# Two program parts joined into one, and a new order of VectorE's work in the mixing stage

**Profile.** The page is one execution under the profiler, slowest core; times in us unless marked ns, Lnnn a source line. Parts: engine busy times, 40 slices in busy tenths (PEclk is TensorE's granted clock), DMA queues, the critical chain, the costliest instruction groups (busy, mean ns, idle before and its releaser), DMA issues. The chain is left out here.

```text
span 2755.4 us, 29224 instructions
## 1 busy us (share of the span) xinstructions
PE 2523.6 (92%) x10970; PEld 1870.7 (68%) x10970; DVE 1833.0 (67%) x2580; ACT 1377.8 (50%) x1896; POOL 107.1 (4%) x52
## 2 busy tenths in 40 slices
PE   5998779978978999999999999999979999997989
PEld 3443335557856777777777777777767978775667
DVE  5347854655557888888888888888874265626563
ACT  3432232432334666666666676666754352315672
POOL 0000000000010000000000000000140000000000
PEclk8989988988989999999999999999989999999999
DMA  7210010154437999999999999999982333222220
GB/s 242 92 61 0 8 54 23 39 185 146 143 134 275 359 358 359 363 361 362 353 360 364 357 358 361 361 354 366 402 343 78 108 107 92 77 92 84 64 75 31
DMA packets 197124, 575.44 MB, mean 209 GB/s; under 512 B 14792, under 2 KB 114248, under 8 KB 161712
## 3 DMA queue, kind: packets, MB, share of 16 engines
q1 hardware_dynamic: 176720, 516.55, 51.1%
q10 hardware_dynamic: 13344, 31.77, 3.0%
q0 software_dynamic: 6912, 25.17, 2.8%
HBM read 552.99 MB, written 20.47 MB: 208 GB/s over the span
## 5 line engine op out<-in xcount | busy, mean ns | idle before, releaser
L1976 DVE TENSOR_TENSOR rounded_ring<-ring,rounded 128x1024 fp32r<-128x1024 f32 x448 | 522.2, 1219 | 27.7 <-ACT rounded L1970 23.6
L1867 PE MATMUL bank<-rounded 128*128 128x512 f32 x1408 | 456.6, 406 | 2.9 <-ACT rounded L1970 2.9
L1970 ACT ACTIVATE rounded<-ring 128x1024 fp32r<-128x1024 f32 x448 | 438.9, 1061 | 2.6 <-DMA ring<-in_w_dn 2.2
L1869 PE MATMUL bank<-rounded 128*128 128x512 f32 x1408 | 436.5, 391 | 0.0
L1867 PEld LDWEIGHTS bank<-rounded 128*128 128x128 f32 x1408 | 261.2, 189 | 78.8 <-issue 19.3
L1869 PEld LDWEIGHTS bank<-rounded 128*128 128x128 f32 x1408 | 265.6, 189 | 57.3
L1976 DVE TENSOR_TENSOR rounded_end<-work,rounded 128x1024 fp32r<-128x1024 f32 x256 | 296.1, 1217 | 2.9 <-ACT rounded L1970 2.9
L1872 PE MATMUL bank<-rounded_ring,rounded 128*128 128x512 f32 x896 | 278.3, 392 | 4.4 <-DVE rounded_ring L1976 4.4
L1970 ACT ACTIVATE rounded<-work 128x1024 fp32r<-128x1024 f32 x256 | 250.2, 1059 | 6.9 <-DMA work<-in_w_dn 6.8
L139 PE MATMUL bank<-h_hi,w_hi 128*128 128x512 f32 x512 | 210.4, 411 | 14.7 <-DVE h_lo L2703 9.2
L2668 DVE TENSOR_TENSOR w_lo<-ring,w_hi 128x1024 fp32r<-128x1024 f32 x100 | 117.9, 1221 | 142.8 <-ACT w_hi L2659 142.7
(11 more groups left out here) (411 smaller groups left out, 4042.6 us busy)
## 6 DMA issues: line engine op xcount, KB each, us to landing
ring<-in_w_gu SPq DMA_DIRECT2D x192, 1024.0 KB, 6.8
work<-in_w_gu SPq DMA_DIRECT2D x64, 1024.0 KB, 5.6
work<-in_w_dn SPq DMA_DIRECT2D x64, 1024.0 KB, 6.9
ring<-in_w_dn SPq DMA_DIRECT2D x64, 1024.0 KB, 7.1
ring<-in_a_w_in SPq DMA_DIRECT2D x24, 1024.0 KB, 5.2
ring<-in_w_in SPq DMA_DIRECT2D x20, 1024.0 KB, 5.3
work<-in_w_ada SPq DMA_DIRECT2D x18, 1024.0 KB, 5.2
expert_rows<-work ACTq DMA_DIRECT2D x31, 512.0 KB, 6.2
```

Source lines behind the costliest of these rows:

```text
L1867: pe.matmul(bank[:, :], lo, w_hi[:, n * 512:(n + 1) * 512], start=first, stop=False)
L1869: pe.matmul(bank[:, :], hi, w_hi[:, n * 512:(n + 1) * 512], start=False, stop=False)
L1970: act.activation(e_w_hi[h % E_HALVES], w, ACT.Copy).then_inc(S["e_hi"], 1)
L1976: dve.tensor_tensor(w_lo, w, e_w_hi[h % E_HALVES].bitcast(F32), ALU.subtract).then_inc(S["e_lo"], 1)
```

**Timings so far.**

| | before |
|---|---|
| median of 3 runs | 2758.44 us (2755.74 to 2760.52) |
| profiled execution, its own time | 2757.16 us |
| its span in the trace | 2755.4 us |
| TensorE (PE) busy | 2523.6 us, 92% |
| VectorE (DVE) busy | 1833.0 us, 67% |
| ScalarE (ACT) busy | 1377.8 us, 50% |
| GpSimd (POOL) busy | 107.1 us, 4% |
| mean granted TensorE clock | 0.956 |

**Task.**

```python
def first_block(x, c, ...):
    cond = jax.nn.silu(c)
    mod = cond @ w_ada[l] + b_ada[l]
    sh_m, sc_m, g_m, sh_f, sc_f, g_f = jnp.split(mod[:, None, :], 6, axis=-1)
    ...
    y_attn = _dsa_attention(...) @ w_attn_o[l]
    y_ssd = _mamba2_ssd(...) @ w_ssm_o[l]      # gated by silu(z), group-wise RMS norm inside
    g_attn, g_ssd = jnp.split(gate_logits, 2, axis=-1)
    mixed = jax.nn.sigmoid(g_attn) * y_attn + jax.nn.sigmoid(g_ssd) * y_ssd
    x = x + g_m * (mixed @ w_out[l])
    h = _rms(x, norm_ffn[l]) * (1.0 + sc_f) + sh_f
    x = x + g_f * _moe(h, ...)
    return x

def reference(...):
    return second_block(first_block(...), ...)
```

**Change tried.** One block of engine programs takes the place of the two. Each engine loads the overflow count into a register of its own in the third expert's turn (`e == 2`) and branches by itself after the experts; a meeting of the five engines stands only inside the branch. TensorE gets explicit waits for the last rows of the experts at the start of the second block. In the mixing, the `w_ada` multiply-adds are spread by a table (`ADA_STEPS`), the weight pieces are queued in the new order of use, and the two halves of the sum have a buffer each. The squares, the norm and the split of the state-space branch move one step later, and the remainder of the branch is formed in one run between steps 3 and 4.

```diff
+        ADA_STEPS = [((), (), (0,)), ((), (1,), (2,)), ((), (3,), (4,)), ((), (5,), (6,)), ((), (7,), (8,)),
+                     ((9,), (10,), (11,)), ((), (12,), (13,)), ((14,), (15,), ())]
+        for j in range(2):
+            plan_gate(j)
+            plan_branch(j)
+        plan_ada(1, 0)
         for j in range(8):
-            for i in (2 * j, 2 * j + 1):
+            for i in ADA_STEPS[j][1] if ADA_STEPS[j][0] else ():
                 plan_ada(1 + i // DK, i % DK)
-            plan_pair(j + 2)
+            plan_gate(j + 2)
+            for i in ADA_STEPS[j][2] if j else ():
+                plan_ada(1 + i // DK, i % DK)
+            plan_branch(j + 2)
+            for i in (ADA_STEPS[j + 1][0] or ADA_STEPS[j + 1][1]) if j < 7 else ():
+                plan_ada(1 + i // DK, i % DK)
...
-                dve.wait_ge(S["mod_mm"], DK + block - 1)
...
-        ada = xs_tok.rearrange(FLAT)[:, 0:2048]
+        ada_sums = [xs_tok.rearrange(FLAT)[:, 0:2048], oT.rearrange(FLAT)]
...
         def pe_mix(pe):
-                if j == 1:
+                if j == 2:
                     for g in range(SG):
...
-                if j == 3:
-                    pe_modulation(pe, 1, ada)
-            pe_modulation(pe, 2, ada)
+                if j == 4:
+                    pe_modulation(pe, 1, ada_sums[0])
+            pe_modulation(pe, 2, ada_sums[1])
...
         def act_mix(act):
-                if j == 0:
+                if j == 1:
                     for tile in range(DK):
                         act.wait_ge(S["yz"], tile + 1)
                         act_square(act, SQ["ssd"] + tile, yT[:, tile, :])
-                if j in (1, 2):
-                    act_rsqrt(act, RS["ssd"] + j - 1)
                 if j in (2, 3):
+                    act_rsqrt(act, RS["ssd"] + j - 2)
...
         def dve_mix(dve):
             for j in range(8):
                 gv = gate_buf[j % 2]
+                if j == 4:
+                    dve_branch_lower(dve, 4, DK)
                 if j:
                     dve_mix_lower(dve, 2 * j + 1)
-                else:
-                    dve_later_ada(dve, 0)
+                dve_later_ada(dve, ADA_STEPS[j][0])
                 dve_mix_lower(dve, 2 * j + 2)
-                dve_later_ada(dve, 2 * j + 1)
+                dve_later_ada(dve, ADA_STEPS[j][1])
...
-                if j < 7:
-                    dve_later_ada(dve, 2 * j + 2)
-                if j == 0:
+                dve_later_ada(dve, ADA_STEPS[j][2])
+                if j == 1:
                     for n in range(DK):
                         dve_branch_squares(dve, n)
-                if j in (1, 2):
-                    g = j - 1
+                if j in (2, 3):
+                    g = j - 2
                     dve.wait_ge(*y_total.at(g + 1))
                     y = dve_rsqrt(dve, RS["ssd"] + g, SQ["ssd"] + DK, psum[2 + g][:, :], 512, EPS)
...
-                if j in (2, 3):
-                    for tile in range(4 * (j - 2), 4 * (j - 2) + 4):
-                        dve.wait_ge(*y_up.at(tile + 1))
-                        dve.tensor_tensor(yT_lo[:, tile, :], ...)
+                if j == 3:
+                    dve_branch_lower(dve, 0, 4)
...
         def act_router_load(act):
-            act.wait_ge(S["mix"], 16)
+            act.wait_ge(S["mod_mm"], DK + 2)
...
+        def overflow(engine):
+            engine.wait_ge(S["b_w_raw"], 1)
+            return engine.value_load(over_i[0:1, 0:1], min_val=0, max_val=1)
...
         def pe_experts(pe):
             for e in range(E):
+                if e == 2:
+                    taken = overflow(pe)
...
+            return taken
...
-        with nc.Block() as block:
-            ...
-        taken = nc.values_load(over_i[0:1, 0:1], min_val=0, max_val=1)
-        with nc.If(taken > 0):
-            with nc.Block() as block:
-                ...
+        def meet(engine, n):
+            engine.drain().then_inc(S["over_meet"], 1)
+            engine.wait_ge(S["over_meet"], 5 * n)
+
+        def settle_overflow(engine, taken, settle):
+            with engine.If(taken > 0):
+                meet(engine, 1)
+                settle(engine)
+                meet(engine, 2)
...
         def pe_gmlp(pe):
             banks = []
+            pe.wait_ge(*last_turned.at(1))
+            pe.wait_ge(S["ye"], 2 * E)
...
             @block.tensor
             def _(pe):
+                pe_input(pe)
+                ...
+                settle_overflow(pe, pe_experts(pe), pe_over)
                 pe_gmlp(pe)
                 pe_rglru(pe)
...
             @block.sync
             def _(sp):
+                ...
+                sp_stored(sp)
+                settle_overflow(sp, overflow(sp), sp_over)
                 sp_weights(sp, n_main + LATE_RING, len(chunks))
```

More of the change, by code:

```diff
@@ L176 @@
 picked0 picked1 picked2 picked3 y_tok_in added
-over_xe over_picked w_lo w_s_in ln_in b_s_in gate_w_in out_store
+over_xe over_picked over_meet w_lo w_s_in ln_in b_s_in gate_w_in out_store
 """.split()
@@ L283, in plan_mix, with plan_gate, plan_branch @@
             mix_chunks.append((name, first, n))
[L285 to L289, removed]
-            else:
[L291 to L295, removed]
+        def plan_gate(j):
+            plan_mix(f"gate{j}", *((w_in, C_G + 256 * j) if j < 8 else (io["w_out"][0], 512 * (j - 8))))
+        def plan_branch(j):
+            w, lo = (io["w_ssm_o" if j >= 4 else "w_attn_o"][0], 256 * (j % 4)) if j < 8 else (io["w_out"][0], 512 * (j - 8) + 256)
+            plan_mix(f"branch{j}", w, lo)
+        ADA_STEPS = [((), (), (0,)), ((), (1,), (2,)), ((), (3,), (4,)), ((), (5,), (6,)), ((), (7,), (8,)),
[4 more added lines that the diff above has]
+        plan_ada(1, 0)
         for j in range(8):
-            for i in (2 * j, 2 * j + 1):
+            for i in ADA_STEPS[j][1] if ADA_STEPS[j][0] else ():
                 plan_ada(1 + i // DK, i % DK)
-            plan_pair(j + 2)
+            plan_gate(j + 2)
[4 more added lines that the diff above has]
+                plan_ada(1 + i // DK, i % DK)
         n_early, n_dense = first_chunk["z"], len(chunks)
@@ L1472, in dve_mixed_lower, with dve_branch_lower @@
                               ).then_inc(mixed_low.sem, 1)
+        def dve_branch_lower(dve, lo, hi):
+            for tile in range(lo, hi):
+                dve.wait_ge(*y_up.at(tile + 1))
+                dve.tensor_tensor(yT_lo[:, tile, :], yT[:, tile, :], yT_hi[:, tile, :].bitcast(F32), ALU.subtract
+                                  ).then_inc(y_low.sem, 1)
         def dve_branch_squares(dve, n):
@@ L1528, in dve_mix @@
                                                  op0=ALU.mult, op1=ALU.mult).then_inc(S["yT"], 1)
-                if j in (2, 3):
-                    for tile in range(4 * (j - 2), 4 * (j - 2) + 4):
-                        dve.wait_ge(*y_up.at(tile + 1))
-                        dve.tensor_tensor(yT_lo[:, tile, :], yT[:, tile, :], yT_hi[:, tile, :].bitcast(F32), ALU.subtract
-                                          ).then_inc(y_low.sem, 1)
+                if j == 3:
+                    dve_branch_lower(dve, 0, 4)
             for tile in range(6, DK):
@@ L1550, in dve_mix, with dve_later_ada @@
                     dve.tensor_tensor(c_row, psum[1][:, 0:E], V("b_router", 0, E), ALU.add).then_inc(S["c_row"], 1)
[L1552 to L1557, removed]
+        def dve_later_ada(dve, steps):
+            for i in steps:
+                half, k = divmod(i, DK)
+                if i == DK + 1:
+                    dve_modulation(dve, 1)
+                dve_ada(dve, 1 + half, k, ada_sums[half])
         room = Room(work)
@@ L2058, in act_experts @@
             for e in range(E):
+                if e == 2:
+                    taken = overflow(act)
                 if e >= 2:
@@ L2154, in dve_experts @@
             for e in range(E):
+                if e == 2:
+                    taken = overflow(dve)
                 dve_select(dve, e)
@@ L2223, in pool_experts @@
             for e in range(E):
+                if e == 2:
+                    taken = overflow(pool)
                 if e + 2 < E:
@@ L2577, in build @@
         layer = ExitStack()
-        work = sb("work_gmlp", [P, late_words - AW // P * T], where=layer)
-        room = Room(work)
+        late_work = sb("work_gmlp", [P, late_words - AW // P * T], where=layer)
+        room = Room(late_work)
         gv_tok = room.take(P, TT, AW)
@@ L2594, in build @@
         layer = ExitStack()
-        work = sb("work_rglru", [P, late_words - AW // P * T], where=layer)
-        room = Room(work)
+        late_work = sb("work_rglru", [P, late_words - AW // P * T], where=layer)
+        room = Room(late_work)
         ybT = uT[:, 0:BT, :]
@@ L3169, in _ @@
             def _(pe):
+                pe_input(pe)
+                pe_projections(pe)
+                pe_attention(pe)
+                pe_ssd(pe)
+                pe_mix(pe)
+                pe_router(pe)
```

(25 more changed lines are left out.)

**Effect.** Faster: a run takes 0.7% less time than it did.

| | before | after |
|---|---|---|
| median | 2758.64 us (4 runs, 2755.74 to 2760.52) | 2738.52 us (4 runs, 2736.03 to 2740.76) |
| profiled execution, its own time | 2757.16 us | 2740.76 us |
| its span in the trace | 2755.4 us | 2739.0 us |
| TensorE (PE) busy | 2523.6 us | 2520.5 us |
| mean granted TensorE clock | 0.956 | 0.960 |

The ratio is 0.993, with a 95% interval of 0.9915 to 0.9944: 20 us less. The lower rows of the table place it: the mixing ends 10.6 us earlier, the experts carry that through (9.9 us), and the seam, the passage from the experts to the second block, adds 5.1 us more by the last turn. That is 15.0 of the 16.4 us that lie between the two profiled executions; the one after the change is the longest of its four. (The last matmul of the experts ends where the idle time of TensorE's next row begins.)

What follows compares the result with a forecast made beforehand. The prediction took TensorE to bound the kernel. It summed 17 us from the mixing plus 8 from the seam less 1 for register loads to 24 us, so 2758.4 - 24 = 2734 us, range 2722 to 2748 us.

Steps and rivals of the forecast that it cites:

- 17 from the mixing: In the mixing, TensorE's 26.0 us of waiting for VectorE would fall to about 9, giving back about 17 us.
- 8 from the seam: Before the second block, the engines' meeting, about 8.4 us of TensorE's idle time, would fall away; counted as 8 us.
- 1 for register loads: In the experts, five register loads would cost about 1 us where TensorE makes its own.
- nothing stands ahead of the first product any more: In the mixing, the new order puts nothing ahead of the first product, so TensorE's 6.7 us wait should go.
- the 6.87 us VectorE sat for a piece of `w_ada`: In the mixing, loading each piece while the one before is not yet due should remove VectorE's 6.87 us wait.
- about 2 and 7: TensorE's waits left in the mixing: about 2 us in step 2, about 7 us between steps 3 and 4.
- 8.4 us of TensorE's 12.25 us pause: Before the second block, about 8.4 us of TensorE's idle time is the engines' meeting, which falls away.
- 3.9 us for the branch and the code behind it: Before the second block, 3.9 us of TensorE's idle time was left in place for the branch and following code.
- The strongest way to the other side: Branches cost the old meeting each, TensorE waits 25 to 30 us before step 4; near 2765 us; slower had 0.05.

**Why the prediction was right, and where its terms were off.**

The forecast was 2734 us, 24 us less: 17 from the mixing, 8 from the seam, less 1 for register loads. The measured time is 2738.5 us, 20 us less, inside the range of 2722 to 2748. The cause is the two parts, each for itself: TensorE's waits in the mixing fell from 26.0 to 18.0 us, and its pause before the second block from 12.25 to 1.80 us, of which about half came back. Run apart, with the new order of the mixing alone the kernel took 2748.4 us, 11.6 us less than the kernel before; with the joined program alone 2752.8 us, 7.2 us less. The sum, 18.8 us, agrees with the 20 us of both within the intervals, which are some 3 to 4 us to either side. That the total came within 5 us is in part luck: the mixing fell short, the term for register loads did not show, and in the seam two errors went opposite ways.

**The mixing was taken for 17 us and gave 8 to 12** (11.6 us in time by itself; 8.3 and 10.6 us by the last tile of the mixing in two traces). The mechanism was right: TensorE waited for VectorE, and it waits less. One claim nearly held, that nothing stands ahead of the first product any more: that wait fell from 6.7 to 1.8 us. The step that failed is that the 6.87 us VectorE sat for a piece of `w_ada` would go. All pieces share one landing buffer, so the next is sent only when the last is used up (sent at 588.42 us, as the multiply-add before it ended, and landed at 593.26); in the new order VectorE still waited 3.53 us in step 2 and 1.63 us in step 3, and then worked 2.35 us on each piece, between the product and the norm. So TensorE kept waits of 7.5 and 8.4 us, where about 2 and 7 were forecast, and 18.0 us in all where 9 were forecast. The 9 us too many are the 5.2 us of waiting for pieces, the 1.8 us that the first product still cost, and about 2 us more in step 2. Those 2 us are a path that the forecast did not have: the wait there was ended by a sigmoid of ScalarE, which came behind four copies of the normed branch (2.62 us) that ScalarE could begin only when VectorE's norm was done. No run takes these copies away, so this last part is read from the rows alone. The mixing ended 10.6 us earlier though TensorE waited only 8.0 us less: it had begun 0.7 us earlier, and the granted clock from 535 to 640 us was 0.91 instead of 0.85. That the pieces are the main reason was shown by a kernel with no piece between product and norm in those two steps. If each us of the piece is a us of TensorE's wait, its waits should be 1.6 us (7.5 less 3.53 and 2.35) and 4.4 us (8.4 less 1.63 and 2.35); they were 1.6 and 4.4 us. It took 2728.5 us, and the mixing ended 12.2 us earlier than with the change as it stands. That is 2.4 us more than the 9.8 us of waiting it took away; beside it the granted clock of that stretch (535 to 640 us) rose from 0.91 to 0.97 of 2.4 GHz. How much of the 2.4 us the clock gave was not measured by itself.

**The seam was taken for 8 us and gave 5 (in the trace) to 7 (in time by itself), out of two errors of opposite sign.** The forecast called 8.4 us of TensorE's 12.25 us pause the meeting of the engines, and kept 3.9 us for the branch and the code behind it.

- The meeting was right, and the trace names who was waited for: GpSimd's drain behind its last gather, 7.66 us in the kernel before, which ended near 2066.1 us, 7.1 us behind TensorE's last matmul of the experts. A meeting of all five engines put back into the new program brought the pause back to 11.65 us and the time to 2749.0 us; a meeting of the four others cost a pause of 6.60 us and no time that the intervals show (2740.3 us).
- The branch did not cost its 3.9 us, but it was not free. TensorE's record of it lasts 4.1 us behind the meeting of five. In the new program it lasts 5.67 us, but it begins at 2044.9 us, while the array works on the experts' last products until 2049.0 us. So some 4.1 us of it are hidden, and the 1.6 us that stick out are nearly the whole of the pause that is left, 1.80 us. (The profile names ScalarE's copy as what ended the pause; that copy ended 0.5 us ahead of the branch, and in all six traces of the joined program the first matmul comes 0.1 to 0.3 us behind the end of TensorE's branch.) The pause shrank by 10.45 us, where 8 had been forecast. The Trainium skill ("Runtime: NRT & Kernel Launch", Instruction fetch mechanics) says that a taken branch out of the prefetched window stalls until the code is fetched, which would explain the length; no run here shows the fetch itself. The Trainium skill ("Advanced Engine Details and Errata", Control Flow Timing) gives about 108 ns for a compare-and-branch. The rows lie below that for ScalarE and VectorE (50 and 72 ns) and far above it for TensorE, and the measurement decides.
- About half of that came back through a wait that the forecast did not have. The old meeting had hidden the last gather of expert rows. In the new program ScalarE issues two loads of 512 KB within 0.4 us of it, the gather lands 9.05 us after its issue, TensorE waits 3.40 us for the sum behind it, and then runs a while at the 1.2 GHz level (0.50 granted). Behind the first twelve matmuls, which took 2.3 us less than before, the stretch to the last turn took 7.6 us more. With these two loads issued later the gather landed in 6.29 us, the wait was 0.3 us, the clock stayed at 1.00, and the stretch from the experts' last matmul to the last turn shrank from 23.9 to 18.2 us. The Trainium skill ("DMA: Bandwidth & Descriptors", SWDGE vs HWDGE vs iDMA) says that queues of both kinds share each DMA engine in turn; the trace shows the engines full, with a DMA share of 1.01 between 2050.5 and 2056.5 us, but not the turns themselves.

**The register loads were taken for 1 us and cannot be seen.** On TensorE they take 0.49 us and some 0.2 us of register work, in the sequencer, and no wait of TensorE is put down to them. The stretch from the last x1 to the experts' last matmul lies between 1268.6 and 1271.5 us in the profiled executions of all eight kernels. Without the loads it was 1268.6 (the kernel before) and 1271.3 us (the new order of the mixing alone), so the spread is larger than the term.

**The strongest way to the other side did not come.** It had each branch cost as much as the old meeting, and TensorE waiting 25 to 30 us before step 4, because the norm stands nearer to its use; the pause was 1.80 us and the wait 8.4 us.

**What to carry to other kernels.**

When a wait is to be taken away, follow what will then be the last to arrive: here the meeting hid a slow gather, and two loads that now start beside it took back half of the seam's gain. A transfer with one landing buffer cannot run ahead of its use, so its multiply-add belongs where no one waits for the engine, not ahead of a norm that another engine needs. Here the meeting cost what its slowest member cost: look for the drains before blaming the block or the branch.

**What the runs showed of the hardware that was not expected.**

- GpSimd's drain behind an indirect gather took 7.57 and 7.66 us, while the gather's own record is 0.94 us long. It ended some 2 us after the gather had landed; what it waits for in these 2 us no run shows.
- The same branch took 50 ns on ScalarE and 4.1 to 5.8 us on TensorE. Begun 4.1 us ahead of the end of the array's work, it showed as a pause of 1.80 us.
- A gather of 512 KB of rows landed 5.3 to 6.3 us after its issue with no load of ScalarE near it, 6.9 us with two loads of 512 KB issued 1.0 and 1.4 us behind it, and 8.6 to 9.05 us with these loads issued within 0.4 us of it.
